# Attention steps in another order around each softmax, and fewer row-sum products in the norms

### What does this kernel compute?

```python
def rmsnorm(x, w):
    y = x * lax.rsqrt(jnp.mean(x * x, axis=-1, keepdims=True) + RMS_EPS)
    return y * w

def memory_cross_attention(h, mem_k, mem_v, w_q, w_o):   # 4 heads of 256, 256 memory tokens
    q = (h @ w_q).reshape(bsz, length, MEM_HEADS, MEM_HEAD_DIM)
    s = jnp.einsum('blhd,bmhd->bhlm', q, mem_k) * (MEM_HEAD_DIM ** -0.5)
    p = jax.nn.softmax(s, axis=-1)
    o = jnp.einsum('bhlm,bmhd->blhd', p, mem_v).reshape(bsz, length, D_MODEL)
    return o @ w_o

x = x + mixing_block(rmsnorm(x, norm_mix))               # ends in w_out
x = x + memory_cross_attention(rmsnorm(x, norm_attn), mem_k, mem_v, w_q, w_o)
x = x + conv_ffn(rmsnorm(x, norm_ffn), conv_prev, w_up, conv_w, conv_b, w_down)   # D_FF 2816
y = rmsnorm(x, norm_final)
```

### Which lines change?

The order in the list changes around each softmax: the parts of `w_q` and `w_o` stand elsewhere, and four parts of the second half of `w_o` come before the first half is finished. To allow that, a `rest` of `w_o` may cover one slot. The squares of norms one and two are taken of both halves in one instruction for each piece, so `rstd` has one product where it had two. For the last norm the first half's products get a step of their own, `rstd0`, ahead of the last parts of `down`. What is computed stays the same.

```diff
--- before.py
+++ after.py
@@ -258,8 +258,11 @@
                     low += [(x, m, piece, 2) for piece in range(2) for x in ("w", "low")]
                 else:
                     got += [("w", m, 0, 1), ("low", m, 0, 1)]
-            if kind in LATE and ((n - FIRST_SLOT[g]) % 4 == 3 or n == LAST_SLOT[g]):
-                got.append(("rest", g, n - (n - FIRST_SLOT[g]) % 4, n))
+            if kind in LATE:
+                at = n - FIRST_SLOT[g]
+                begin = at if kind == "w_o" and at < 2 else 2 if kind == "w_o" else at - at % 4
+                if at % 4 == 3 or n == LAST_SLOT[g] or kind == "w_o" and at < 2:
+                    got.append(("rest", g, FIRST_SLOT[g] + begin, n))
         return got + low
 
     def narrow(kind, i):
@@ -349,16 +352,17 @@
     c, d = cut(parts("w_q", 0), 2)
     out += [("res", 1, 0)] + a + [("xt", 1, 0)] + b + [("kt", 0), ("kt", 1), ("res", 1, 1)] + c + [("xt", 1, 1), ("kt", 2), ("kt", 3)]
     out += d[:2] + [("rstd", 1)] + d[2:] + turned("w_q", 0)[0]
-    a, b, c, d, e = cut(parts("w_q", 1), 1, 2, 4, 6)
+
+    def two(kind, i):
+        got = parts(kind, i)
+        return [x for x in got if x[0] == "part"], [x for x in got if x[0] == "rest"]
+
+    (q1, q_rest), (o0, o0_rest), (o1, o1_rest) = two("w_q", 1), two("w_o", 0), two("w_o", 1)
     turn, post = turned("w_q", 0)[1]
-    out += a + [turn] + b + [post, ("att", 0, "s"), ("att", 0, "exp")] + c + [("att", 0, "norm")] + d
-    out += [("att", 0, "pt")] + e + turned("w_q", 1)[0] + [("att", 0, "pv0")]
-    turn, post = turned("w_q", 1)[1]
-    out += [turn, post, ("att", 0, "pv1"), ("att", 1, "s"), ("att", 1, "exp")]
-    a, b, c, d = cut(parts("w_o", 0), 2, 3, 4)
-    out += a + [("att", 1, "norm")] + b + [("att", 1, "pt")] + c + [("att", 1, "pv0"), ("att", 1, "pv1")] + d + [("res", 2, 0)]
-    a, b = cut(parts("w_o", 1), 2)
-    out += a + [("xt", 2, 0)] + b + [("res", 2, 1)]
+    out += q1[:3] + [turn] + q1[3:4] + [post, ("att", 0, "s"), ("att", 0, "exp")] + q1[4:] + q_rest + turned("w_q", 1)[0]
+    out += [("att", 0, "norm"), ("att", 0, "pt")] + turned("w_q", 1)[1] + [("att", 0, "pv0"), ("att", 0, "pv1"), ("att", 1, "s"), ("att", 1, "exp")]
+    out += o0[:4] + o1[:4] + [("att", 1, "norm"), ("att", 1, "pt")] + o0_rest[:1] + [("att", 1, "pv0"), ("att", 1, "pv1")] + o0_rest[1:2]
+    out += o0[4:] + o0_rest[2:] + [("res", 2, 0)] + o1[4:6] + [("xt", 2, 0)] + o1[6:] + o1_rest + [("res", 2, 1)]
     late = [("xt", 2, 1), ("rstd", 2)]
     for i in range(FB):
         got = parts("up", i)
@@ -369,7 +373,7 @@
     n = [x[0] for x in got].index("rest")
     out += got[:n] + late + got[n:]
     a, b, c = cut(parts("down", 1), 4, NF - 4)
-    out += a + [("res", 3, 0)] + b + [("last",)] + c + [("res", 3, 1), ("rstd", 3), ("finish",)]
+    out += a + [("res", 3, 0)] + b + [("last",), ("rstd0",)] + c + [("res", 3, 1), ("rstd", 3), ("finish",)]
     parts_of = [x for x in out if x[0] == "part"]
     assert len(set(parts_of)) == len(parts_of) and sorted(parts_of, key=lambda x: x[1:3]) == sorted(parts_of)
     assert [x[1] for x in out if x[0] == "w" and x[2] == x[3] - 1] == SPLIT
@@ -670,7 +674,7 @@
         turn_pe = Steps(sem("turn_pe"), [(g, ["t"]) for g in range(len(OUTS)) if OUTS[g][0] in turned_kinds])
 
         res_dve = Steps(sem("res_dve"), [(s, ["add0", "add1"]) for s in (1, 2, 3)])
-        res_act = Steps(sem("res_act"), [(s, ["sq0", "sq1"]) for s in (1, 2, 3)])
+        res_act = Steps(sem("res_act"), [(1, ["sq1"]), (2, ["sq1"]), (3, ["sq0", "sq1"])])
         xt_pe = Steps(sem("xt_pe"), [(s, ["t0", "t1"]) for s in (1, 2)])
         xt_dve = Steps(sem("xt_dve"), [(s, ["xw0", "xw1"]) for s in (1, 2)])
         rstd_pe = Steps(sem("rstd_pe"), [(s, ["sum"]) for s in (1, 2, 3)])
@@ -941,15 +945,21 @@
                     q = pe.transpose(turned_to(pm[:, b, :], r), packed(x_pk[:, b, :])[:, r, :], ident[:])
                 q.then_inc(*xt_pe.did(s, f"t{b}"))
 
+            def squares(s, b, start):
+
+                pe.wait_ge(*res_act.at(s, f"sq{b}"))
+                for x, same in enumerate((same64, same32)):
+                    q = mm(pm[:, 1, PACK + x:PACK + x + 1], same[:], ssq[:, s, b, x:x + 1], start and (x == 0 or s < 3), b == 1, within=s == 3 and x > 0)
+                return q
+
+            def rstd0():
+                squares(3, 0, True)
+
             def rstd(s):
 
                 if s < 3:
                     pe.wait_ge(*xt_dve.at(s, "xw1"))
-                pe.wait_ge(*res_act.at(s, "sq1"))
-                for x, same in enumerate((same64, same32)):
-                    for b in range(2):
-                        q = mm(pm[:, 1, PACK + x:PACK + x + 1], same[:], ssq[:, s, b, x:x + 1], b == 0, b == 1)
-                q.then_inc(*rstd_pe.did(s, "sum"))
+                squares(s, 1, s < 3).then_inc(*rstd_pe.did(s, "sum"))
 
             def x_(c):
 
@@ -1233,7 +1243,7 @@
                     q.then_inc(*at_pe.did(h, ph))
 
             handlers = {"x": x_, "part": part, "gate_rows": gate_rows, "l2": l2, "rg": rg, "gda": gda, "inv": inv, "gdn": gdn,
-                        "hg": hg, "mix_out": mix_out, "kt": kt, "att": attention, "turn": turn, "xt": xt, "rstd": rstd, "rest": rest}
+                        "hg": hg, "mix_out": mix_out, "kt": kt, "att": attention, "turn": turn, "xt": xt, "rstd": rstd, "rstd0": rstd0, "rest": rest}
             for what, *args in SCHED:
                 if what in handlers:
                     handlers[what](*args)
@@ -1878,8 +1888,11 @@
                 act.wait_ge(*res_dve.at(s, f"add{b}"))
                 if s == 1:
                     act.wait_ge(*mo_act.at(0, "st"))
+                if s < 3 and b == 0:
+                    return
+                halves = b if s == 3 else slice(0, 2)
                 for x in range(2):
-                    q = f(yrow[:, b, PART[x]], x_pk[:, b, PART[x]], ACT.Square, accum_out=ssq[:, s, b, x:x + 1])
+                    q = f(yrow[:, halves, PART[x]], x_pk[:, halves, PART[x]], ACT.Square, accum_out=ssq[:, s, b, x:x + 1])
                 q.then_inc(*res_act.did(s, f"sq{b}"))
 
             def last():
```

### What does the profiler show before the change?

How to read it: one execution, slowest core, us unless ns; L and a number is a source line. 1 busy time by engine, 2 the same in 40 slices (tenths; PEclk the granted TensorE clock), 3 DMA queues, 4 the chain that set the end, 5 groups by cost and what they waited for, 6 DMA issues and landing times.

```text
span 431.1 us, 10835 instructions; the slowest of 8 cores (426.2 to 431.1 us)
## 1 busy us (share of the span) xinstructions
PE 389.8 (90%) x4586; PEld 288.2 (67%) x4586; DVE 214.2 (50%) x537; ACT 178.6 (41%) x370; POOL 131.0 (30%) x152
## 2 busy tenths in 40 slices
PE   2999999989886988997789999998899999999994
PEld 2777786768664676645578778675666767676773
DVE  0387889865865354733385712212211456655201
ACT  4655577888722554264824435052202211111021
POOL 1255497873421111107446994100000000000000
PEclk9999999999996899998999999999979999999998
DMA  7996514041001102289613674799999999999901
GB/s 196 292 322 214 197 49 146 2 146 49 2 3 54 53 10 77 83 261 309 240 49 114 181 243 129 220 326 305 333 340 336 306 333 324 337 305 336 327 31 36
DMA packets 23995, 82.08 MB, mean 190 GB/s; under 512 B 3270, under 2 KB 4326, under 8 KB 23820
## 3 DMA queue, kind: packets, MB, share of 16 engines
q1 hardware_dynamic: 22950, 78.56, 57.1%
q0 software_dynamic: 784, 2.82, 1.8%
q10 hardware_dynamic: 214, 0.03, 0.0%
HBM read 78.50 MB, written 2.89 MB: 189 GB/s over the span
## 4 chain that ended last, share of the span: by engine, by line
PE 68%; DVE 11%; POOL 6%; ACT 6%; issue 5%; DMA 3%; ACTq 0%; SPq 0%; DVEq 0%; POOLq 0%
PE pg L811 53%; PE pm L811 10%; POOL t_WL L2185 3%; DMA t_more_raw<-in_weights_dram 2%; PE pg L920 1%; POOL t_lev L2196 1%; DMA t_kvT<-in_x_dram 1%; ACT t_tmp L1782 1%; DVE t_XL L1274 1%; ACT L1782 1%; PE pm L1097 1%; DVE pg L1322 1%; ACT t_WH L1782 1%; DVE t_past L1261 1%; DVE t_past L1263 1%
## 5 line engine op out<-in xcount | busy, mean ns | idle before, releaser
L2185 POOL TENSOR_TENSOR t_WL<-t_raw,t_WH 128x512 fp32r<-128x512 f32 (+1 forms) x30 | 54.4, 1828 | 39.3 <-ACT t_WH L1782 39.0
L811 PE MATMUL pg<-t_XH,t_WH 128*128 128x512 f32 (+1 forms) x120 | 50.1, 418 | 2.3 <-POOL t_WL L2185 1.3
L811 PE MATMUL pg<-t_WH,t_XH 128*128 128x512 f32 x128 | 44.6, 411 | 3.6 <-DVE t_Kn L1291 2.2
L811 PE MATMUL pg<-t_XL,t_WH 128*128 128x512 f32 (+1 forms) x120 | 47.2, 394 | 0.0
L811 PE MATMUL pg<-t_XH,t_WL 128*128 128x512 f32 x112 | 43.9, 392 | 0.0
L2346 POOL TENSOR_TENSOR t_yrow<-t_x_pk,t_w_final 128x384 f32<-128x384 f32 x1 | 1.0, 997 | 136.4 <-ACT t_yrow L1782 136.4
L811 PE MATMUL pg<-t_more_raw,t_xw 128*32 128x128 f32 (+1 forms) x624 | 38.9, 311 | 0.0
L1782 ACT ACT_TABLE_LOAD x27 | 34.6, 1283 | 1.7 <-PEq L2473 1.3
L811 PEld LDWEIGHTS pg<-t_more_raw,t_xw 128*32 128x32 f32 (+1 forms) x624 | 25.1, 119 | 9.8 <-issue 3.8
L811 PEld LDWEIGHTS pg<-t_WH,t_XH 128*128 128x128 f32 x128 | 24.2, 189 | 10.6 <-issue 3.0
L811 PEld LDWEIGHTS pg<-t_XH,t_WH 128*128 128x128 f32 (+1 forms) x120 | 22.0, 183 | 10.5 <-DVE t_XL L1274 2.9
(11 more groups left out here) (330 smaller groups left out, 754.8 us busy)
## 6 DMA issues: line engine op xcount, KB each, us to landing
t_raw<-in_weights_dram SPq DMA_DIRECT2D x52, 512.0 KB, 4.9
t_more_raw<-in_weights_dram SPq DMA_DIRECT2D x43, 512.0 KB, 18.6
t_last_raw<-in_weights_dram SPq DMA_DIRECT2D x39, 512.0 KB, 19.4
t_kvT<-in_x_dram SPq DMA_DIRECT2D x4, 512.0 KB, 7.9
t_tmp<-in_mem_prompt_dram SPq DMA_DIRECT2D x1, 1024.0 KB, 11.9
t_memT<-in_mem_cols_dram SPq DMA_DIRECT2D x1, 1024.0 KB, 14.2
t_Kn<-in_cache_mem_k_dram SPq DMA_DIRECT2D x1, 1024.0 KB, 6.6
t_Vn<-in_cache_mem_v_dram SPq DMA_DIRECT2D x1, 1024.0 KB, 6.6
```

The lines of the kernel that those rows point to most:

```text
L811: return pe.matmul(out, lhsT, rhs, start=start, stop=stop, skip_group_check=within)
L2185: q = pool.tensor_tensor(low_of(n)[:, m], buffer(n)[:, m], high_of(n)[:, m].bitcast(F32), ALU.subtract)
```

### How long did it take before?

| | before |
|---|---|
| time, median of 3 runs | 433.71 us (432.03 to 441.49) |
| profiled execution: time, span | 433.1 us, 431.1 us (core 3, the slowest; others 426.2 to 430.9) |
| busy | TensorE 389.8 us (90%), VectorE 214.2, ScalarE 178.6, GpSimd 131.0 |
| chain that ended last | TensorE 68%, VectorE 11%, GpSimd 6%, ScalarE 6%, issue 5%, DMA 3% |
| 292.5 to 315 us (attention) | TensorE busy 19.60 us, granted clock 0.91, DMA 322 GB/s |
| 331 to 424 us (feed-forward) | TensorE busy 93.00 us, granted clock 1.00, DMA 278 GB/s |

### Did it help?

Change in run time: -1.2%.

The kernel after takes 428.76 us (median of 4 runs, 428.52 to 429.06) against 434.45 us before in the same comparison (median of 4 runs, 432.03 to 441.49). The ratio leaves out the run of 441.49 us, which is a slow one. It is 0.9876 with a 95% interval of 0.9844 to 0.9909, so about 5.4 us are gone (3.9 to 6.8). The profiled execution took 428.79 us, its slowest core was core 1 with a span of 426.8 us.

A forecast was written before the change was run, and what follows sets the result against it. The prediction took TensorE to bound the kernel. Without the clock it summed 2.6 + 1.0 = 3.6 us, booked 4 us in all, and predicted 429.5 us, between 426.5 and 432.5.

The forecast's parts named there:

- The softmax waits: Attention: longer product stretches behind the scores outlast each softmax of about 3 us, so 2.56 us of TensorE idle time goes.
- The clock: Behind the second softmax wait: without its drop core 3 gains 7 us, the slowest core only what core 0 does.
- the prediction's reading: Clock on the slowest core: the slowest are as often cores without a drop, so ending drops gains 1 us or less.
- The row sums of norms one and two: Norms one and two: row sums fall from eight records to four, 1.05 us becomes 0.53 us, twice.
- The last norm: Kernel's end: four of eight records leave the tail for an earlier full stretch of TensorE, so nothing net is booked.
- The way to slower: Narrow stretch of turn, transposes, value products and next scores: if the clock falls behind it on every core, 3.5 us lost.

### Why was the prediction right, and where it was off?

The main cause of the 5.4 us is the attention's order, which gives TensorE work through both softmaxes. With that alone put into the kernel before, it took 429.79 us against 435.4 us (ratio 0.9872, 0.9829 to 0.9915), and with the norms' part alone 435.16 us against 435.4 us (ratio 1.0002, 0.9974 to 1.0031). The prediction said 429.5 us between 426.5 and 432.5; measured are 428.76 us.

- **The softmax waits.** It said that the longer stretch of products behind each set of scores outlasts the softmax of 3 us, so that 2.56 us of idle time go, that one small wait goes and another of 0.3 us comes. Right: waits of 0.27, 1.07 and 1.50 us became one of 0.44 us, 2.40 us less. The products behind the scores took 3.76 and 3.60 us up to the transposes, less than the 4.2 and 4.1 us of the prediction and still enough. The distance between the row sums of the first two norms fell from 37.55 us on the best core to 34.97 us with the new order alone.
- **The clock.** It said that on a core with a drop behind the second wait 3.4 us more would go, but that the slowest core gains only what a core without a drop does, and it booked 0.4 us. The mechanism was right: the drop cost 3.21 us on three cores, 1.6 us on two and nothing on three, and none was left after. The 0.4 us is probably too low. Filling the waits with products that nothing reads, so that the clock stayed at 1.00 on all cores while nothing came earlier, made the kernel 1.3 us faster (432.98 against 434.48 us, ratio 0.997), but with an interval of 0.1 to 2.5 us that holds the 0.4 us too. In the one profiled execution before, the prediction's reading fits: the slowest core, with a span of 431.1 us, had lost 3.21 us to the clock, and without that a core with the full clock, at 430.9 us, would have ended last, 0.2 us earlier. Over all its executions the filled kernel gained 1.3 us, so in others the slowest core was probably one with a drop, further behind the rest; no profile shows this. The Trainium skill, "TensorE: Matmul & The Clock Gate", section "HAM oscillation — how this bites in real kernels", tells that a wait between bursts of products can throw TensorE back to half its clock, and the cure is to keep it busy; the trace agrees, with a granted clock of 0.61 and 0.70 behind 1.50 us of idle time on core 3 and 1.00 once that time was filled. The wait in the page's example is 3 to 5 us long; here shorter ones were enough.
- **The row sums of norms one and two.** It said 1.05 us becomes 0.53 us, twice, 1.0 us in sum. The four records took 0.61 us and each gave 0.45 us back, 0.9 us in sum. This is read from distances in the traces; in the time of the kernel with the norms' part alone it can't be told from scatter.
- **The last norm.** It said that four of eight records move out of the tail into a full stretch and nothing net is won. Measured, the tail (from the last residual add to the reciprocal) fell by 0.43 us, from 2.73 to 2.30 us, and the stream of products ahead of it grew by 0.68 us, so this part loses 0.25 us. With the four records put back at the end, ahead of the wait for the second half's squares, they were hidden in that wait: the stream lost its 0.68 us and the tail stayed at 2.30 us.
- **The way to slower.** It named a clock that falls behind the narrow stretch of turn, transposes, value products and scores. It didn't: 1.00 on every core there.

The terms add to 2.6 us for the order, 1.3 us for the clock and 0.9 - 0.25 us for the norms, 4.5 us. The measured 5.4 us has an interval of 3.9 to 6.8 us, so the times can't tell the 0.9 us between them from scatter. The two profiled executions can, for the mean of the eight cores: from the first norm's row sums to the last reciprocal it took 138.2 us before and 132.8 us after, 5.4 us less. Order and norms give 3.2 us of it and the drops 1.6 us; the remaining 0.5 us are single gaps and longer last row sums on some cores before, which no core showed after. Whether the change took these away or chance did is open.

So no step had its direction wrong. Furthest off are the clock's gain on the slowest core, 0.4 us where 1.3 us were measured, and the last norm's "nothing net", by a quarter of a microsecond.

### What carries over to other kernels?

Work that is there anyway and doesn't depend on a softmax belongs behind its scores, and enough of it to outlast the chain: three weight steps left a wait of 1.50 us, eight left none. Price an idle gap of the bounding engine twice, by its length and by the clock behind it, and for a time that the slowest of several cores sets, ask how many cores the drop hits, not only whether the one that ended last had it. When a sum of two halves ends a kernel, first let each half wait for its own input at the end: the early place in a full stream cost 0.68 us, and the end was no shorter for it.

### What did the runs show of the hardware?

Idle gaps far shorter than the slow stretch that follows them were enough for the clock: waits of 1.07 us and, 10 us later, 1.50 us cost up to 3.21 us, and with the same program on some cores nothing. Filling the second alone with 1.46 us of products kept 1.00 on all eight cores, in one execution.

A product of 64 output rows and 256 columns took 0.24 us a record when it stood alone (1.46 us for six), where the kernel's own, issued in pairs to the two halves of the output partitions, show 0.13 us (1.03 us for eight). The scores, 76 output rows and not paired, took 0.24 us as well (1.95 us for eight). The Trainium skill, "TensorE: Matmul & The Clock Gate", section "Why this matters for your kernels", says that products with few output rows run at the same time when their outputs lie in different column groups; the figures here fit that.

Single cores had one gap of 0.15 to 1.5 us in the stream of weight products for which the profile names only issue: 1.5 us on core 6 of the kernel before, 1.5 us on core 7 with the new order alone, none on any core of the kernel after from the first norm's row sums on. They add to the scatter of the slowest core; what makes them stays open.
